# Expert 0 of a mixture of experts fetches its token rows by indirect DMA

## What was changed

Expert 0's rows are now fetched by the same indirect DMA, transposed and split by `row_columns`, `row_hi` and `row_lo`. VectorE forms `meta`, the slots, the count and `sel`, then the indices (`slots_of`), and only then `hlo` and the gates. TensorE runs 20 filler matmuls (`keep_clock`) between the slots and the wait for the rows. The gather by matmul stays for the second pass.

```diff
@@ -376,9 +376,9 @@
             pool.dma_start(h_rows[0:TOK, :].rearrange("(t p) d -> p t d", p=P), xg_ffn).then_inc(rows_out, 16)
             pool.wait_ge(zero_out, 16)
             pool.wait_ge(rows_out, 16)
-            for e in range(1, NE):
-                if e > 1:
-                    pool.wait_ge(r_filled, 2 * (e - 1))
+            for e in range(NE):
+                if e:
+                    pool.wait_ge(r_filled, 2 * e)
                 pool.wait_ge(ix_ready, e + 1)
                 pool.indirect_dma_start(hrow[:], None, h_rows, bass.IndirectOffsetOnAxis(ap=idx[:, 0:1], axis=0),
                                         bounds_check=TOK + P - 1, oob_is_err=False).then_inc(row_in, 16)
@@ -601,9 +601,9 @@
                         act.wait_ge(a_filled, k * 6 + (6 * k0 + j + 1))
                         a_hi_part(j, last)
                     if k0 and not last and 22 <= i < 26:
-                        gather_copy(k * 4 + (i - 17 + 4), i - 22)
+                        gather_copy(k * 4 + (i - 17), i - 22)
                     if not k0 and not last and i in (22, 23):
-                        row_hi(i - 22, k * 2 + (i - 21))
+                        row_hi(i - 22, k * 2 + (i - 19))
                     if i == 5:
                         act.wait_ge(rs_taken, k + (k0 + 1))
                     if i == 26 and not last:
@@ -650,10 +650,12 @@
                 if p:
                     for i in range(3):
                         split(base + i)
-                for k, part in enumerate(FIRST_PARTS):
-                    gather_copy(4 * p + k + 1, part)
-                if not p:
-                    act.wait_ge(rows_out, 16)
+                if p:
+                    for k, part in enumerate(FIRST_PARTS):
+                        gather_copy(k + 1, part)
+                else:
+                    for j in range(2):
+                        row_hi(j, j + 1)
                 for i in range(3, 5):
                     split(base + i)
                 with act.Fori(0, NE - 1) as e:
@@ -975,35 +977,22 @@
             dve.wait_ge(msk_ready, 1)
             mask = chosen[:].bitcast(f32)
             link(nc.vector.tensor_scalar(far, mask, -FAR, FAR, ALU.mult, ALU.add))
-            dve.wait_ge(rk_filled, 1)
-            link(nc.vector.tensor_tensor(slot, ps[:, 7, 0:T * NE].rearrange("p (t e) -> p t e", t=T), far, ALU.add))
-
-            def select(e):
-
-                for t in range(T):
-                    nc.vector.tensor_scalar(sel[:, t, :], iota, slot[:, t, bass.ds(e, 1)], None,
-                                            ALU.is_equal).then_inc(sel_ready, 1)
-
-            select(0)
-
-            dve.wait_ge(h_split, 2)
-            for t in range(T):
-                nc.vector.tensor_tensor(hlo[:, t, :], xg_ffn[:, t, :], hhi[:, t, :].bitcast(f32),
-                                        ALU.subtract).then_inc(h_split, 1)
             link(nc.vector.tensor_copy(meta[:, :, 0], own_index[:, 0:2]))
             link(nc.vector.tensor_copy(meta[:, :, 1], own_index[:, 2:3].to_broadcast([P, T])))
             link(nc.vector.tensor_copy(meta[:, :, 2], small[:, 6:8]))
             nc.vector.tensor_tensor(meta[:, :, 3], small[:, 6:8], meta[:, :, 2].bitcast(f32),
                                     ALU.subtract).then_inc(meta_ready, 1)
-
-            dve.wait_ge(ex_ready, 1)
-            link(nc.vector.tensor_tensor(gate, ex1, mask, ALU.mult))
-            link(nc.vector.tensor_reduce(den[:, :, 0], gate, op=ALU.add, axis=AX.X))
-            link(nc.vector.reciprocal(den[:, :, 1], den[:, :, 0]))
-            link(nc.vector.tensor_tensor(gate, gate, den[:, :, 1:2].to_broadcast([P, T, NE]), ALU.mult))
+            dve.wait_ge(rk_filled, 1)
+            link(nc.vector.tensor_tensor(slot, ps[:, 7, 0:T * NE].rearrange("p (t e) -> p t e", t=T), far, ALU.add))
+
+            def select(e):
+
+                for t in range(T):
+                    nc.vector.tensor_scalar(sel[:, t, :], iota, slot[:, t, bass.ds(e, 1)], None,
+                                            ALU.is_equal).then_inc(sel_ready, 1)
+
             link(nc.vector.tensor_reduce(vmax[:, 0, 1:2], ps[:, 7, T * NE:(T + 1) * NE], op=ALU.max, axis=AX.X))
             nc.vector.tensor_copy(cnt[:], vmax[:, 0, 1:2]).then_inc(cnt_ready, 1)
-
             def slots_of(k, k1):
 
                 dve.wait_ge(ix_filled, k + k1)
@@ -1019,6 +1008,20 @@
             def take_scale():
 
                 nc.vector.tensor_tensor(rs_slot[:], seen_slot[:, 2:3], seen_slot[:, 3:4], ALU.add).then_inc(rs_taken, 1)
+
+            select(0)
+
+            slots_of(0, 1)
+            take_scale()
+            dve.wait_ge(h_split, 2)
+            for t in range(T):
+                nc.vector.tensor_tensor(hlo[:, t, :], xg_ffn[:, t, :], hhi[:, t, :].bitcast(f32),
+                                        ALU.subtract).then_inc(h_split, 1)
+            dve.wait_ge(ex_ready, 1)
+            link(nc.vector.tensor_tensor(gate, ex1, mask, ALU.mult))
+            link(nc.vector.tensor_reduce(den[:, :, 0], gate, op=ALU.add, axis=AX.X))
+            link(nc.vector.reciprocal(den[:, :, 1], den[:, :, 0]))
+            link(nc.vector.tensor_tensor(gate, gate, den[:, :, 1:2].to_broadcast([P, T, NE]), ALU.mult))
 
             def row_lo(j, seen):
 
@@ -1074,7 +1077,7 @@
                         dve.wait_ge(m_mul, k * 4 + (4 * k0 + 4))
                         take_scale()
                     if not k0 and not last and i in (22, 23):
-                        row_lo(i - 22, k * 2 + (i - 21))
+                        row_lo(i - 22, k * 2 + (i - 19))
                     if i == 26 and not last:
                         for half in range(2):
                             dve.wait_ge(m_yhi, k * 2 + (2 * k0 + half + 1))
@@ -1126,8 +1129,12 @@
                     select(0)
                 for i in range(0 if p else 2, 3):
                     split(base + i)
-                slots_of(0, NE * p + 1)
-                take_scale()
+                if p:
+                    slots_of(0, NE + 1)
+                    take_scale()
+                else:
+                    for j in range(2):
+                        row_lo(j, j + 1)
                 for i in range(3, 5):
                     split(base + i)
                 with dve.Fori(0, NE - 1) as e:
@@ -1609,9 +1616,9 @@
                     if i in (20, 21, 22):
                         pe.wait_ge(a_lo_done, k * 6 + (6 * k0 + i - 16))
                     if i == 24 and k0:
-                        pe.wait_ge(g_freed, k * 4 + (4 + 6))
+                        pe.wait_ge(g_freed, k * 4 + 6)
                     if i in (24, 26) and not k0:
-                        pe.wait_ge(r_lo, k * 2 + (1 + (i - 24) // 2))
+                        pe.wait_ge(r_lo, k * 2 + (3 + (i - 24) // 2))
                     if last and i == 16:
                         pe.wait_ge(m_silu, k * 4 + (4 * k0 + 4))
                     moe_unit(i, base, off, last)
@@ -1638,16 +1645,16 @@
                         a_columns(i - 13, last)
                     if k0 and not last and 19 <= i < 23:
                         if i == 22:
-                            pe.wait_ge(g_freed, k * 4 + (4 + 5))
+                            pe.wait_ge(g_freed, k * 4 + 5)
                         gather(i - 19)
                     if not k0 and not last and i in (19, 20):
                         if i == 19:
-                            pe.wait_ge(row_in, k * 16 + 16)
+                            pe.wait_ge(row_in, k * 16 + 32)
                         row_columns(i - 19)
                     if i == 25 and k0:
-                        pe.wait_ge(g_freed, k * 4 + (4 + 8))
+                        pe.wait_ge(g_freed, k * 4 + 8)
                     if i == 25 and not k0:
-                        pe.wait_ge(r_lo, k * 2 + 2)
+                        pe.wait_ge(r_lo, k * 2 + 4)
                     if i == 25:
                         for t in range(T):
                             for half in range(2):
@@ -1658,29 +1665,43 @@
 
             def experts(p):
                 base = U_MOE + p * NE * U_EXPERT
-                pe.wait_ge(sel_ready, 2 * NE * p + 2)
-                gather(0)
-                gather(2)
-                pe.wait_ge(g_freed, 4 * p + 1)
-
-                def gather_lo():
-                    pe.wait_ge(h_split, 4)
-                    gather(1)
-                    gather(3)
-
-                first_half_rows_unit(base, gather_lo, lambda: pe.wait_ge(g_freed, 4 * p + 4))
-                if p == 0:
+                if not p:
                     pe.wait_ge(meta_ready, 1)
                     pe.wait_ge(cnt_ready, 1)
-                slots_of(2 * NE * p + 2)
-                for i in range(1, 4):
-                    moe_unit(i, base, 0)
+                    slots_of(2)
+                    keep_clock(20)
+                    pe.wait_ge(row_in, 16)
+                    for j in range(2):
+                        row_columns(j)
+                    for i in range(4):
```

(27 more changed lines are left out.)

## The computation

```python
def moe_swiglu(h, w_router, w_gate, w_up, w_down):
    x = h.reshape(-1, d)
    logits = (x @ w_router).astype(jnp.float32)
    top_val, top_idx = lax.top_k(logits, TOP_K)          # TOP_K = 2 of 8 experts
    gates = jax.nn.softmax(top_val, axis=-1)
    ...
    def expert_block(args):
        xb, e = args
        return (jax.nn.silu(xb @ w_gate[e]) * (xb @ w_up[e])) @ w_down[e]   # 1024 -> 2816 -> 1024
    ...
    out = jax.ops.segment_sum(y, stok, num_segments=n)   # y: rows times their gates
```

## Baseline

| what | value |
|---|---|
| median of three runs | 1242.65 us (1241.62 to 1242.71) |
| the profiled execution, its own time | 1242.49 us |
| its span in the profile | 1240.7 us |
| granted TensorE clock, mean | 0.996 of full |
| TensorE matmul busy (PE) | 1220.0 us, 98% |
| VectorE busy (DVE) | 937.8 us, 76% |
| ScalarE busy (ACT) | 789.5 us, 64% |
| GpSimd busy (POOL) | 25.9 us, 2% |
| bytes read from HBM | 352.52 MB |
| share of PE in the chain that ended last | 95% |

### Its profile

How to read it: one execution, slowest core, us unless ns; L and a number is a source line. 1 busy time by engine, 2 the same in 40 slices (tenths; PEclk the granted TensorE clock), 3 DMA queues, 4 the chain that set the end, 5 groups by cost and what they waited for, 6 DMA issues and landing times.

```text
span 1240.7 us, 17562 instructions
## 1 busy us (share of the span) xinstructions
PE 1220.0 (98%) x7133; PEld 1107.0 (89%) x7133; DVE 937.8 (76%) x691; ACT 789.5 (64%) x638; POOL 25.9 (2%) x14
## 2 busy tenths in 40 slices
PE   8999999999999999999999999999999999999996
PEld 7999999999999988888888888888888888888885
DVE  5656544455564678888888889889888888888885
ACT  5575534332557577677777767777777767776774
POOL 0000000000000001001001001001000000100000
PEclk9999999999999999999999999999999999999998
DMA  9744665555444659999999999999999999999991
GB/s 294 223 155 141 203 203 187 186 187 159 137 155 150 246 203 376 359 342 370 359 350 359 360 349 358 361 345 351 370 355 346 382 348 350 371 348 344 362 356 70
DMA packets 110753, 355.86 MB, mean 287 GB/s; under 512 B 6512, under 2 KB 66288, under 8 KB 102512
## 3 DMA queue, kind: packets, MB, share of 16 engines
q1 hardware_dynamic: 108992, 349.39, 78.3%
q0 software_dynamic: 1424, 5.24, 1.0%
q10 hardware_dynamic: 288, 0.52, 0.1%
HBM read 352.52 MB, written 2.62 MB: 286 GB/s over the span
## 4 chain that ended last, share of the span: by engine, by line
PE 95%; DVE 1%; ACT 1%; DMA 1%; issue 1%; SPq 0%; DVEq 0%; ACTq 0%
PE ps L1177 91%; PE ps L1532 2%; DMA xs<-in_x_dram 1%; PE ps L1262 1%; ACT whi L396 1%; DVE wlo L709 1%; PE ps L1545 0%; PE ps L1433 0%; PE ps L1336 0%; PE ps L1304 0%; ACT whi L403 0%; ACT hhi L556 0%; PE ps L1620 0%; DVE xs L1100 0%; DVE hTlo L760 0%
## 5 line engine op out<-in xcount | busy, mean ns | idle before, releaser
L709 DVE TENSOR_TENSOR wlo<-raw,whi 128x2816 fp32r<-128x2816 f32 (+1 forms) x245 | 732.6, 2996 | 235.3 <-ACT whi L403 132.6
L396 ACT ACTIVATE whi<-raw 128x2816 fp32r<-128x2816 f32 x195 | 499.6, 2562 | 233.4 <-PE ps L1177 233.4
L1177 PE MATMUL ps<-whi,hThi 128*128 128x468 f32 (+2 forms) x1504 | 429.6, 341 | 2.4 <-DVE hTlo L760 1.7
L1177 PE MATMUL ps<-wlo,hThi 128*128 128x468 f32 (+2 forms) x1504 | 423.3, 337 | 0.0
L1177 PE MATMUL ps<-whi,hTlo 128*128 128x468 f32 (+2 forms) x1504 | 423.3, 337 | 0.0
L1177 PEld LDWEIGHTS ps<-wlo,hThi 128*128 128x128 f32 x1504 | 285.2, 190 | 19.3
L1177 PEld LDWEIGHTS ps<-whi,hThi 128*128 128x128 f32 x1504 | 282.4, 190 | 22.3 <-issue 3.7
L1177 PEld LDWEIGHTS ps<-whi,hTlo 128*128 128x128 f32 x1504 | 284.9, 189 | 19.2
L403 ACT ACTIVATE whi<-raw 128x2048 fp32r<-128x2048 f32 (+1 forms) x50 | 109.2, 2184 | 142.4 <-PE ps L1177 136.5
L1177 PE MATMUL ps<-whi,aThi 128*128 128x512 f32 (+1 forms) x492 | 148.5, 357 | 0.2 <-DVE wlo L709 0.2
L1177 PE MATMUL ps<-whi,aTlo 128*128 128x512 f32 (+1 forms) x492 | 145.2, 351 | 0.0
(11 more groups left out here) (192 smaller groups left out, 664.5 us busy)
## 6 DMA issues: line engine op xcount, KB each, us to landing
raw<-in_moe_w_gate_dram SPq DMA_DIRECT2D x64, 1408.0 KB, 8.3
raw<-in_moe_w_up_dram SPq DMA_DIRECT2D x64, 1408.0 KB, 8.3
raw<-in_moe_w_down_dram SPq DMA_DIRECT2D x64, 1408.0 KB, 8.2
raw<-in_w_in_dram SPq DMA_DIRECT2D x21, 1024.0 KB, 5.4
raw<-in_dense_w_gate_dram SPq DMA_DIRECT2D x8, 1408.0 KB, 6.2
raw<-in_dense_w_up_dram SPq DMA_DIRECT2D x8, 1408.0 KB, 6.3
raw<-in_dense_w_down_dram SPq DMA_DIRECT2D x8, 1408.0 KB, 6.4
raw<-in_w_out_dram SPq DMA_DIRECT2D x8, 1024.0 KB, 5.2
```

What stands on the lines that cost most here:

```text
L396: nc.scalar.activation(whi[:, s, :], slot, ACT.Copy).then_inc(hi_ready, 1)
L709: nc.vector.tensor_tensor(wlo[:, s, start:width], slot[:, start:width], whi[:, s, start:width].bitcast(f32), ALU.subtract).then_inc(lo_rea ...
L1177: return nc.tensor.matmul(out_ap, lhsT, rhs, start=start, stop=stop)
```

## A guess before measuring

TensorE was taken to bound the kernel. Unit 0 starting at 449.1 instead of 441.6 gave 7.5 us, plus 1 us for a lower clock: 8.5 us in sum, so 1251.2 us, between 1248.3 and 1256.0.

## Measured

Run time stayed within half a per cent, up by 0.5%.

The changed kernel takes 1250.0 us (median of 17 runs, 1246.69 to 1252.04) against 1242.65 us before (17 runs, 1241.61 to 1248.42): 7.35 us more by the medians. The ratio is 1.005, with a 95% interval of 1.0042 to 1.0057. The profiled execution took 1250.05 us, its span is 1248.3 us and its mean granted clock 0.992 (before: 1242.49, 1240.7 and 0.996). TensorE's matmul side is busy 1224.9 us in place of 1220.0.

The account below looks back on a forecast made before the run.

Parts of the forecast that it names:

- Whatever delays the first unit is paid in full: Expert 0's first unit: TensorE bounds all behind it, so any delay is paid in full unless something later had been waiting.
- The feared way out: Experts, 600 to 1200 us: DMA engines set the pace, weights run ahead, delay absorbed, 1242.6 us; same 0.03, faster 0.02.
- The matmul gather falls away: Ahead of expert 0's unit 0: about 4.5 us of matmuls and waits go; without a break unit 0 would begin at 441.6.
- Slots read at 438.3: Before expert 0's fetch: ranks at 436.2, VectorE some 1.3 us, slot matmuls 0.5, so slots read at about 438.3.
- The fetch, 7 us from GpSimd's start to the landing: Expert 0's indirect transfer: estimated 7 us with DMA engines idle, landing at 447.1; the usual 10.4 would make the sum 12.
- Transposes, high part, low part: 2.0 us: Between expert 0's landed rows and unit 0: these add about 2.0 us, so unit 0 starts at 449.1.
- The lower clock, 1 us: Unit 0, after TensorE idles some 6 us behind the fillers: could cost up to 4 us more, put at 1 us.

## Looking back

### Why the prediction was right

The prediction was 1251.2 us, in a range of 1248.3 to 1256.0; 1250.0 was measured. The main cause of the measured 7.35 us is that a latency chain was put in place of work TensorE did itself. The index, GpSimd's start, the indirect transfer and its landing now stand one behind the other ahead of expert 0's first matmul, while TensorE, which bounds the kernel, waits and then gets the lower clock. Two kernels show it, both with the change's transposes and splits and without its 20 filler matmuls (taking these out alone made no difference: 1250.03 against 1249.84 us):

- With the rows in place early and the rows' low part taken first on VectorE the kernel took 1242.93 us, against 1243.38 for the kernel before on the same chip, that is -0.45 us (95% interval some -2.0 to 0.5).
- With the low part first but the fetch kept it took 1250.93 us against 1243.76, +7.2 us (6.0 to 9.3).

So some 7.6 us hang on the fetch, the lower clock behind its wait included. Ranks and slots stand ahead of expert 0 in both kernels, so what costs is what comes behind them.

Point by point:

- Whatever delays the first unit is paid in full. It held. Unit 0 ended 8.4 us later, the last full weight split of ScalarE started 8.24 us later, and TensorE is busy in all of 600 to 1200 us in both kernels. The feared way out, that the weights run ahead in the wait and the delay is absorbed, did not come: the DMA share of that stretch is 0.95, against 0.96 before.
- The matmul gather falls away, and with it some 4.5 us. This comes from the trace before alone: unit 0 ended at 445.63 there and needs 4.0 us, so without the gather in between it would have stood at 441.6. No run took the gather out with nothing in its place. Against that mark unit 0 began at 447.33, 5.7 us later. Of these the new chain has 4.6, and 1.1 are the ranks, which came late.
- Slots read at 438.3: measured 438.88, by two misses against each other. The forecast's parts (ranks at 436.2, then 1.3 and 0.5 us) add up to 438.0 and not 438.3, and from the ranks on the slots took 1.5 us (437.39 to 438.88) where 2.1 had been allowed. The ranks in turn came 1.1 us later than in the trace before, since the 14 filler matmuls of the router part took 3.78 us in place of 2.50, at a granted clock of 0.50 (first line before, second line after):

```profile
432.73 2.50 PE L1177 MATMUL ps<-whi 128*128 128x352 f32 x14
...
433.12 3.78 PE L1184 MATMUL ps<-whi 128*128 128x352 f32 x14
```

TensorE's instructions up to there are the same. Of the eight traces of changed kernels six show the lower clock there and two don't. The kernel before has one trace, without it, but its executions scatter from 1241.6 up to 1248.4 us, and in its 36 executions on the three chips of the experiments the mean granted clock lay between 0.991 and 0.996. Whether the change makes the late ranks likelier was not settled, so part of the 7.35 us may be this and not the chain.
- The fetch, 7 us from GpSimd's start to the landing. This term was too large: 4.54 us (440.68 to 445.22). Two parts had been read from transfers under load: GpSimd's instruction took 1.19 us and not 3.28, and the rows landed 3.35 us behind it. The Trainium skill, "DMA: Bandwidth & Descriptors", section "Anatomy of one DMA", fits a transfer issued by GpSimd with 2.0 us plus its bytes over 436,000 per us. For these 512 KB its estimate is 3.2 us. The 3.35 us behind the instruction agree; the 4.54 us from its start are 1.3 us more. The seven later ones, with weights streaming, don't follow it: the median over all eight is 10.8 us from issue.
- Transposes, high part, low part: 2.0 us. Measured 2.1 (445.22 to 447.33).
- The lower clock, 1 us. In the trace this term was too small. TensorE idled 3.1 us for the rows and 0.9 us for the low part, the granted clock fell to 0.50, and unit 0 took 6.7 us in place of 4.0. In another execution of the same kernel it took 5.5. With 42 fillers in place of 20 the clock stayed at 1.00 and unit 0 took 4.1 us. That kernel took 1.0 us less by the medians (1248.81 against 1249.84), which is within their scatter. The Trainium skill, "TensorE: Matmul & The Clock Gate", section "What's actually happening", has the half rate of 1.2 GHz as TensorE's idle state; this trace agrees, with 0.50 granted behind the idle time.

Misses stood against each other: in the trace the fetch was 2.5 us too long, the clock 1.7 and the slots 0.6 us too short. The sum forecast was 8.5 us, the trace has 8.4 at unit 0, and the medians 7.35. That it came out so close is in part luck. And one hold was not seen at all, as it lay just behind the fetch. With the rows there early but VectorE's order kept, `hlo`, gates and a weight split of 3.09 us stood ahead of the low part of the rows, and the kernel still took 1248.89 us; with the low part put first it took 1242.93.

### What to carry to other kernels

A transfer that a computed index must start is free only where another expert's work covers it; for the first consumer the whole chain from index to landed data is bare, and here the matmuls on data that was already on the chip were cheaper than a wait of that length. Price the wait twice on TensorE: the idle time, and the slower first matmuls behind it. When a long wait is taken away and little comes of it, look for in-order work on another engine that ends at the same time; only both edits together show what either is worth.

### What the runs showed of the hardware

- The same indirect transfer of 128 rows of 4 KB (512 KB) took GpSimd 1.06 to 1.19 us and landed 4.3 to 4.5 us after its start where the DMA engines carried nothing else, and took 3.3 us and landed after 10.4 to 11.7 us (kernel before) where weights streamed at a DMA share near 0.96. Why GpSimd's own part is longer there was not tried.
- GpSimd started the instruction about 1.0 us after the index was written (439.73 to 440.68 in the changed kernel).
- Twenty filler matmuls, followed by 3.1 us of idle time and then the transposes, didn't keep the clock for unit 0; with 42, and 0.97 us idle ahead of unit 0, it stayed. At the lower clock three of unit 0's matmuls came 1.17 us apart in place of 0.64.
- The write of the 1 MB `h_rows` took from 5.8 to 8.4 us from issue to landing in the traces.
